# Feature-major input projections of a second transformer block become token-major pairs of seven block products, turned by TensorE

### Which function is being tuned?

```python
def diff_attention(q, k, v, lam, bias_tab):
    B, S = q.shape[0], q.shape[1]
    nq = S // Q_BLOCK
    scale = DIFF_QK_DIM ** -0.5
    qb = q.reshape(B, nq, Q_BLOCK, 2, DIFF_HEADS, DIFF_QK_DIM).transpose(1, 0, 2, 3, 4, 5)
    kpos = jnp.arange(S, dtype=jnp.int32)

    def one_block(args):
        qblk, i = args
        qpos = i * Q_BLOCK + jnp.arange(Q_BLOCK, dtype=jnp.int32)
        bias = bias_tab[t5_bucket(kpos[None, :] - qpos[:, None])]
        bias = jnp.transpose(bias, (2, 0, 1)).astype(jnp.float32)
        s = jnp.einsum('bqmhd,bkmhd->bmhqk', qblk, k,
                       preferred_element_type=jnp.float32) * scale + bias
        p = jax.nn.softmax(s, axis=-1)
        w = p[:, 0] - lam * p[:, 1]
        return jnp.einsum('bhqk,bkhe->bqhe', w.astype(v.dtype), v)

    out = lax.map(one_block, (qb, jnp.arange(nq, dtype=jnp.int32)))
    return out.transpose(1, 0, 2, 3, 4).reshape(B, S, DIFF_HEADS, DIFF_V_DIM)

def memory_attention(q, mk, mv):
    s = jnp.einsum('bshd,bmhd->bhsm', q, mk,
                   preferred_element_type=jnp.float32) * (MEM_HEAD_DIM ** -0.5)
    p = jax.nn.softmax(s, axis=-1)
    return jnp.einsum('bhsm,bmhd->bshd', p.astype(mv.dtype), mv)

def mixer_layer(x, mem, layer_idx, g_norm, w_in, lam_p, w_mem_kv, g_mem,
                w_br_diff, w_br_dil, w_br_mem, w_out, rel_bias):
    B, S, _ = x.shape
    h = rmsnorm(x, g_norm)
    z = jnp.einsum('bsd,dn->bsn', h, w_in)
    splits = np.cumsum(IN_SIZES)[:-1].tolist()
    dq, dk, dv, dg, lq, lk, lv, lg, mq, mg, mgate = jnp.split(z, splits, axis=-1)

    lam_init = 0.8 - 0.6 * math.exp(-0.3 * layer_idx)
    lp = lam_p.astype(jnp.float32)
    lam = jnp.exp(jnp.dot(lp[0], lp[1])) - jnp.exp(jnp.dot(lp[2], lp[3])) + lam_init
    o_a = diff_attention(dq.reshape(B, S, 2, DIFF_HEADS, DIFF_QK_DIM),
                         dk.reshape(B, S, 2, DIFF_HEADS, DIFF_QK_DIM),
                         dv.reshape(B, S, DIFF_HEADS, DIFF_V_DIM),
                         lam, rel_bias[:, :DIFF_HEADS])
    o_a = rmsnorm(o_a) * (1.0 - lam_init)
    y_a = jnp.einsum('bse,ed->bsd', o_a.reshape(B, S, DIFF_WIDTH) * jax.nn.silu(dg), w_br_diff)

    lq = lq.reshape(B, S, N_DIL_GROUPS, DIL_HEADS, DIL_HEAD_DIM)
    lk = lk.reshape(B, S, N_DIL_GROUPS, DIL_HEADS, DIL_HEAD_DIM)
    lv = lv.reshape(B, S, N_DIL_GROUPS, DIL_HEADS, DIL_HEAD_DIM)
    outs, lses = [], []
    for g, (window, dilation) in enumerate(DIL_GROUPS):
        c0 = DIFF_HEADS + g * DIL_HEADS
        o_g, lse_g = dilated_group(lq[:, :, g], lk[:, :, g], lv[:, :, g], window, dilation,
                                   rel_bias[:, c0:c0 + DIL_HEADS])
        outs.append(o_g.astype(jnp.float32))
        lses.append(lse_g)
    wts = jax.nn.softmax(jnp.stack(lses, axis=0), axis=0)
    o_b = jnp.einsum('gbsh,gbshe->bshe', wts, jnp.stack(outs, axis=0)).astype(x.dtype)
    y_b = jnp.einsum('bse,ed->bsd', o_b.reshape(B, S, DIL_WIDTH) * jax.nn.silu(lg), w_br_dil)

    mem_n = rmsnorm(mem, g_mem)
    kv = jnp.einsum('bmd,dn->bmn', mem_n, w_mem_kv).reshape(B, mem.shape[1], 2, MEM_HEADS, MEM_HEAD_DIM)
    o_m = memory_attention(mq.reshape(B, S, MEM_HEADS, MEM_HEAD_DIM), kv[:, :, 0], kv[:, :, 1])
    y_m = jnp.einsum('bse,ed->bsd', o_m.reshape(B, S, MEM_WIDTH) * jax.nn.silu(mg), w_br_mem)

    gates = jax.nn.sigmoid(mgate).reshape(B, S, N_BRANCH, D_MODEL)
    merged = gates[:, :, 0] * y_a + gates[:, :, 1] * y_b + gates[:, :, 2] * y_m
    return x + jnp.einsum('bsd,de->bse', merged, w_out)

def second_block(x, mem, g_norm, w_in, diff_lambda, w_mem_kv, g_mem,
              w_br_diff, w_br_dil, w_br_mem, w_out, rel_bias, g_final):
    for l in range(DEPTH):
        x = mixer_layer(x, mem, l, g_norm[l], w_in[l], diff_lambda[l], w_mem_kv[l], g_mem[l],
                        w_br_diff[l], w_br_dil[l], w_br_mem[l], w_out[l], rel_bias)
    return rmsnorm(x, g_final)
```

### Which lines change?

Chunks 0 to 3 and 8 to 13 become pairs, and 18 is paired with 19. Their outputs come out token-major in two staging buffers (18 in `dgt`), and TensorE turns them in tiles of 128 x 128 during a later pair ("qk0 t0" is the pair of chunk 0, token tile 0); ScalarE copies the turned tiles to `dqk`, `lqk` and `mqT`. The diff heads, one to a chunk before, now stand two to a pair in three pairs; the combination of the diff outputs for `br_diff` (`combine_x(DIFF_PAIR)`) moves from chunk 19 to the end of the pair of 18. The plain forms of `product` and `take` go.

```diff
     w = [("w_in", c) for c in range(26)]
-    plan = [(w[c], None, None) for c in (4, 5, 6, 7, 0, 1, 2, 3)]
-    plan += [(w[8 + h], ("diff", h), None) for h in range(7)] + [(w[15], None, None)]
+    plan = [(w[c], None, None) for c in (4, 5, 6, 7, 0, 1)]
+    plan += [(w[2], None, "qk0 t0"), (w[3], None, "qk0 t1"), (w[8], None, "qk2"), (w[9], ("diff", 0), None)]
+    plan += [(w[10], ("diff", 1), "qk8 t0"), (w[11], ("diff", 2), "qk8 t1")]
+    plan += [(w[12], ("diff", 3), "qk10 t0"), (w[13], ("diff", 4), "qk10 t1")]
+    plan += [(w[14], ("diff", 5), "qk12 t0"), (w[15], ("diff", 6), "qk12 t1")]
     plan += [(w[16], ("diff", 7), None), (w[17], None, None), (w[20], ("dil", 0), None), (w[21], None, "diff")]
-    plan += [(w[18], ("dil", 1), None), (w[19], ("dil", 2), None), (("br_diff", 0), ("dil", 3), None),
+    plan += [(w[18], ("dil", 1), None), (w[19], ("dil", 2), None), (("br_diff", 0), ("dil", 3), "mq"),
              (("br_diff", 1), None, None)]
     plan += [(w[22], ("mem", 0), "dil"), (w[23], ("mem", 1), None), (("br_dil", 0), ("mem", 2), None),
              (w[24], ("mem", 3), None), (w[25], None, "mem"), (("br_mem", 0), None, None),
 
 PLAN = layer_plan()
 PAIRS = [i for i, (c, _, _) in enumerate(PLAN)
-         if c == ("br_diff", 0) or (c[0] == "w_in" and c[1] in (4, 6, 14, 16, 20, 22, 24))]
-HALVES = [4 if c[0] in ("br_dil", "br_mem") or i in PAIRS else 3 if i - 1 in PAIRS else 2
-          for i, (c, _, _) in enumerate(PLAN)]
+         if c == ("br_diff", 0) or (c[0] == "w_in" and c[1] % 2 == 0)]
+HALVES = [3 if i - 1 in PAIRS else 2 if c[0] == "w_out" else 4 for i, (c, _, _) in enumerate(PLAN)]
 LASTS = len(PLAN) - 2
 VALUES, GATE = 0, 2
 ORDER = [(VALUES, 0), (VALUES, 2), (GATE, 0), (GATE, 2)]
 MAPS = dict(diff=2, mem=1)
 TURNS = dict(diff=1, dil=2, mem=1)
 JOB_SCALE = dict(diff=DQ ** -0.5, dil=HD ** -0.5, mem=HD ** -0.5)
-TILES = dict(diff=KD, dil=LH, mem=MH, merged=KD)
+TILES = dict(diff=KD, dil=LH, mem=MH, merged=KD, qk2=KD, mq=MH)
...
+        staged = [carve(arena, 14336, TT, D), carve(arena, 14336 + TT * D, TT, D)]
+        staged_of = {0: staged[1], 2: staged[0], 8: staged[1], 10: staged[0], 12: staged[1], 18: dgt}
...
-        tanh_parts = (S3[:, 0, :], PT3[:, 1, :], PT3[:, 2, :], S3[:, 1, :])
+        def tanh_part(c, j):
+
+            if c == 18:
+                return dgt[:, j - 1, CW:]
+            return (S3[:, 0, :], PT3[:, 1, :], PT3[:, 2, :], S3[:, 1, :])[j]
+
...
+            if c in (0, 2, 8, 10, 12) and i != DIFF_PAIR:
+                return [staged_of[c][:, t, cc * CW:(cc + 1) * CW] for t in range(TT) for cc in range(2)]
+            if c == 18:
+                return [d for t in range(TT) for d in (dgt[:, t, 0:CW], mgt[:, t, :])]
...
+        def turned_tiles(after):
+
+            if after in gate_of:
+                return [([gate_of[after][:, t, k * P:(k + 1) * P] for k in (2 * c, 2 * c + 1) for t in range(TT)],
+                         turned_of[after][:, 2 * c:2 * c + 2, :]) for c in range(TILES[after] // 2)]
+            if after == "mq":
+                return [([dgt[:, t, k * P:(k + 1) * P] for k in range(MH)], mqT[:, :, t * P:(t + 1) * P])
+                        for t in range(TT)]
+            c, to = staged_chunk(after), dqk if staged_chunk(after) < 4 else lqk
+            f = 4 * (c if c < 4 else c - 8)
+            tiles = (0, 1) if after == "qk2" else (int(after[-1]),)
+            return [([staged_of[c][:, t, k * P:(k + 1) * P] for k in range(k0, k0 + 4)],
+                     to[:, f + k0:f + k0 + 4, t * P:(t + 1) * P]) for t in tiles for k0 in (0, 4)]
+
+        def staged_chunk(after):
+
+            return 18 if after == "mq" else int(after[2:].split()[0])
+
+        def wait_after(pe, l, after):
+
+            if after in gate_of:
+                pe.wait_ge(sem(f"{after}_ready2"), (TT + 1) * (l + 1) if after == "diff" else l + 1)
+            else:
+                i = chunk_of("w_in", staged_chunk(after))
+                done = 2 if after.endswith("t0") else 4
+                pe.wait_ge(sem("pair_out"), 4 * (l * (len(PAIRS) - 1) + PAIRS.index(i) - 1) + done)
 
...
-                last = dict(diff=chunk_of("w_in", 3), dil=chunk_of("w_in", 17), mem=chunk_of("w_in", 18))[kind]
                 if h == 0:
-                    wait_taken(pe, l, last)
+                    last = dict(diff="qk2", dil="qk12 t1", mem="mq")[kind]
+                    pe.wait_ge(sem("turn_read"), turns(l, last) + TILES[last] // 2)
+                    if kind == "dil":
+                        wait_taken(pe, l, chunk_of("w_in", 17))
                     if kind == "mem":
...
-            def product(l, i, half, k0=0, k1=KD):
-                (name, c), s, n = PLAN[i][0], i % CRINGS, AT[i, half]
-                if half == 0 and k0 == 0:
+            def product(l, i, half):
+                name, s, n = PLAN[i][0][0], i % CRINGS, AT[i, half]
+                if half == 0:
                     wait_chunk(pe, l, i)
-                if k0 == 0:
-                    pe.wait_ge(taken_of(l, n), products(l, n) // 2 + 1)
-                bank = ps[:, bank_at(l, n), :]
-                w = cslots[s]
-                if by_feature(name, c):
-                    for u in range(2):
-                        f = 2 * half + u
-                        for k in range(KD):
-                            m = nc.tensor.matmul(bank[:, u * T:(u + 1) * T], w[:, k, f * P:(f + 1) * P], xT[:, k, :],
-                                                 start=(k == 0), stop=(k == KD - 1))
-                elif name in ("br_dil", "br_mem"):
-                    x_, w = (obT if name == "br_dil" else omT), cslots_wide[s]
-                    t, cc = half // 2, half % 2
-                    for k in range(KD // 2):
-                        m = nc.tensor.matmul(bank, x_[:, k, t * P:(t + 1) * P], w[:, k, cc * CW:(cc + 1) * CW],
-                                             start=(k == 0), stop=(k == KD // 2 - 1))
-                else:
-                    for k in range(k0, k1):
-                        m = nc.tensor.matmul(bank, xT[:, k, half * P:(half + 1) * P], w[:, k, :],
-                                             start=(k == 0), stop=(k == KD - 1))
-                if k1 == KD:
-                    m.then_inc(sem("bank_full"), 1)
+                pe.wait_ge(taken_of(l, n), products(l, n) // 2 + 1)
+                x_, w = (obT if name == "br_dil" else omT), cslots_wide[s]
+                t, cc = half // 2, half % 2
+                for k in range(KD // 2):
+                    m = nc.tensor.matmul(ps[:, bank_at(l, n), :], x_[:, k, t * P:(t + 1) * P],
+                                         w[:, k, cc * CW:(cc + 1) * CW], start=(k == 0), stop=(k == KD // 2 - 1))
+                m.then_inc(sem("bank_full"), 1)
 
...
             def turn_after(l, after):
-                pe.wait_ge(sem(f"{after}_ready2"), (TT + 1) * (l + 1) if after == "diff" else l + 1)
-                turn_tiles([[gate_of[after][:, t, k * P:(k + 1) * P] for k in (2 * c, 2 * c + 1)
-                             for t in range(TT)] for c in range(TILES[after] // 2)])
+                wait_after(pe, l, after)
+                turn_tiles([src for src, _ in turned_tiles(after)])
...
-                    scores(l, *job1, job_n + 1)
+                    scores(l, *job1, job_n + bool(job0))
                 pair_product(l, i, 3)
                 pair_product(l, i, 4)
                 if job1:
-                    turn(l, *job1, job_n + 1)
+                    turn(l, *job1, job_n + bool(job0))
                 if after1:
                     turn_after(l, after1)
                 pair_product(l, i, 5)
                 if job1:
-                    values(l, *job1, job_n + 1)
+                    values(l, *job1, job_n + bool(job0))
                 pair_product(l, i, 6)
                 return job_n + (1 if job0 else 0) + (1 if job1 else 0)
...
-                if c == 6 or (c == 16 and which % 2):
-                    nc.scalar.activation(tanh_parts[j], part, ACT.Tanh, scale=0.5).then_inc(sem("tanh_ready"), 1)
+                if c == 6 or (c in (16, 18) and which % 2):
+                    nc.scalar.activation(tanh_part(c, j), part, ACT.Tanh, scale=0.5).then_inc(sem("tanh_ready"), 1)
...
+                if after0:
+                    take_after(after0)
                 if job0 and job0[0] == "diff":
                     square_head(l, job0[1], job_n)
-                if after0:
-                    take_after(after0)
                 if job1:
-                    exps(l, *job1, job_n + 1)
+                    exps(l, *job1, job_n + bool(job0))
                 copy_product(l, i, 3, o22)
...
+                if job1 and job1[0] == "diff":
+                    square_head(l, job1[1], job_n + bool(job0))
...
-                    if c == 6 or (c == 16 and which % 2):
-                        wait_tanh()
+                    if c == 6 or (c in (16, 18) and which % 2):
+                        wait_tanh(5 if (c, j) == (18, 1) else 1)
```

(41 more changed lines are left out.)

### What does the profiler show before the change?

How to read it: one execution, slowest core, us unless ns; L and a number is a source line. 1 busy time by engine, 2 the same in 40 slices (tenths; PEclk the granted TensorE clock), 3 DMA queues, 4 the chain that set the end, 5 groups by cost and what they waited for, 6 DMA issues and landing times.

```text
span 2078.3 us, 35046 instructions
## 1 busy us (share of the span) xinstructions
PE 1822.0 (88%) x15030; PEld 1208.6 (58%) x15030; DVE 756.2 (36%) x1288; ACT 385.1 (19%) x889; POOL 127.6 (6%) x186
## 2 busy tenths in 40 slices
PE   8998776777699877766769999999999999999998
PEld 4756455455557555554554588746554588746553
DVE  5651111111144111111105503473757503474656
ACT  4511011011022101100112112222221112222121
POOL 1200000000000000000001401200221001200000
PEclk9999988988899989889989999999999999999999
DMA  8599999999999999999998863443646563443331
GB/s 334 177 365 415 419 421 420 420 420 420 420 397 378 420 420 421 420 420 420 420 419 311 178 202 129 135 162 122 172 154 210 118 206 127 137 153 130 132 122 61
DMA packets 155639, 588.62 MB, mean 283 GB/s; under 512 B 16468, under 2 KB 34260, under 8 KB 106456
## 3 DMA queue, kind: packets, MB, share of 16 engines
q1 hardware_dynamic: 146936, 567.45, 70.9%
q0 software_dynamic: 8544, 18.89, 3.7%
HBM read 577.90 MB, written 8.39 MB: 282 GB/s over the span
## 4 chain that ended last, share of the span: by engine, by line
PE 62%; DMA 17%; SPq 12%; DVE 6%; issue 2%; ACT 1%; DVEq 0%; ACTq 0%
PE ps L640 17%; DMA ring<-in_moe_w_dram 16%; PE ps L607 15%; SPq L1397 8%; PE ps L1677 5%; SPq L1406 4%; PE ps L1657 3%; PE ps L1712 3%; PE ps L613 2%; PE ps L584 1%; PE ps L1968 1%; PE ps L617 1%; PE ps L523 1%; PE ps L557 1%; PE ps L1732 1%
## 5 line engine op out<-in xcount | busy, mean ns | idle before, releaser
L1677 PE MATMUL ps<-ring,xT 128*32 128x128 f32 x8192 | 302.8, 306 | 177.9 <-DMA ring<-in_moe_w_dram 171.9
L1677 PEld LDWEIGHTS ps<-ring,xT 128*32 128x32 f32 x8192 | 262.9, 121 | 243.7 <-DMA ring<-in_moe_w_dram 186.1
L607 PE MATMUL ps<-xT,ring 128*128 128x256 f32 x1408 | 310.1, 380 | 0.0
L607 PEld LDWEIGHTS ps<-xT,ring 128*128 128x128 f32 x1408 | 265.3, 190 | 39.7 <-issue 4.9
L2394 DVE TENSOR_TENSOR arena<-arena,ps 128x256 f32<-128x256 f32 x32 | 13.5, 421 | 558.3 <-ACT arena L2062 558.3
L1089 DVE TENSOR_TENSOR ring<-ring 128x2048 f32<-128x2048 f32 x64 | 146.7, 2292 | 15.6 <-PE ps L640 6.9
L640 PE MATMUL ps<-ring,xT 128*128 128x512 f32 x336 | 151.1, 594 | 0.5 <-ACT xT L774 0.5
L1712 PE MATMUL ps<-arena 128*32 128x512 f32 x768 | 120.1, 607 | 31.6 <-DVE arena L2394 31.6
L1330 POOL DMA_DIRECT2D ring<-gap_bias x160 | 96.4, 672 | 796.9 <-DMA ring<-in_w_in_dram 475.4
L1657 PE MATMUL ps<-arena,x_tm 128*128 128x128 f32 x1024 | 137.3, 291 | 0.0
L1657 PEld LDWEIGHTS ps<-arena,x_tm 128*128 128x128 f32 x1024 | 128.9, 205 | 10.8 <-issue 10.7
(11 more groups left out here) (316 smaller groups left out, 2003.0 us busy)
## 6 DMA issues: line engine op xcount, KB each, us to landing
ring<-in_moe_w_dram SPq DMA_DIRECT2D x287, 1024.0 KB, 26.1
arena<-in_moe_w_dram SPq DMA_DIRECT2D x89, 1024.0 KB, 26.8
ring<-in_w_in_dram SPq DMA_DIRECT2D x44, 2048.0 KB, 8.5
ring<-in_w_in_dram SPq DMA_DIRECT2D x16, 1024.0 KB, 12.1
ring<-in_w_br_diff_dram SPq DMA_DIRECT2D x4, 2048.0 KB, 10.5
ring<-in_w_out_dram SPq DMA_DIRECT2D x4, 2048.0 KB, 8.0
arena<-in_moe_w_dram SPq DMA_DIRECT2D x14, 512.0 KB, 15.6
ring<-in_w_mem_kv_dram SPq DMA_DIRECT2D x3, 2048.0 KB, 18.9
```

The lines of the kernel that those rows point to most:

```text
L607: m = nc.tensor.matmul(bank[:, u * T:(u + 1) * T], w[:, k, f * P:(f + 1) * P], xT[:, k, :], start=(k == 0), stop=(k == KD - 1))
L1677: m = nc.tensor.matmul(ps[SL * q:SL * q + SL, g % 2, s * P:(s + 1) * P], xs[:, g % 2, k, s * SL:(s + 1) * SL], w[:, c0:c0 + 2 * P - 1:2], ...
```

### What were the times without the change?

| | before |
|---|---|
| median of 3 runs | 2079.07 us (2078.0 to 2079.63) |
| span of the profiled execution | 2078.3 us |
| TensorE matmul busy | 1822.0 us, 88% of the span |
| VectorE busy | 756.2 us, 36% |
| ScalarE busy | 385.1 us, 19% |

### What was predicted before the run?

TensorE was taken to bound the second block. Chunks 8 to 15 at 132 or 133 us against 125, chunks 0 to 3 saving 5, 18 and 19 saving 2, diff combination costing 4: about 4 slower a layer, 2086 us, range 2066 to 2097.

### Did it help?

Change in run time: +2.0%.

The changed kernel takes 2120.51 us (median of 4, 2119.09 to 2120.73) against 2079.35 us before (median of 4, 2078.0 to 2079.98): ratio 1.020, 95% interval 1.0188 to 1.0212. It is 41 us slower; 7 us slower and at most 18 was forecast.

A forecast was written before the change was run, and what follows sets the result against it.

The forecast's parts named there:

- VectorE's order inside a pair: Second block, pairs: VectorE's serial order of work was expected to eat the 24 us of TensorE time gained.
- The direction: Whole kernel: slower, given chance 0.50; faster 0.32, within 0.2% 0.18.
- 34 us a pair: Pairs with two diff heads, three a layer: estimated 34 us each, 1.4 more than before.
- The second turn: Two-head pair: TensorE's turn of the second head was put about 2.4 us late, behind VectorE's weighting.
- The stops for turned banks: Turns of three banks in a row in a pair: some 0.3 us each.
- The sum of products, heads and turns: Pair with two heads: these alone were put at about 30.6 us.
- Chunks 8 and 9: Their pair in each layer of the second block: gains nothing.
- Chunks 0 to 3: As pairs in the second block: save 5 us a layer.
- the weights arrive ahead of their use: Second block: TensorE is the limit, working nearly without a gap; DMA queues and VectorE deliver ahead of it.
- Chunks 18 and 19, br_diff: The pair saves 2 us a layer; the combination of the diff outputs, now behind it, costs about 4.
- The gain itself: Six pairs a layer: 43 us less of products, 19 us more of turns, leaving 24 us of TensorE time.
- The way to the other side: VectorE's lateness hides behind the products: 24 us less some 8 of bank waits, about 2063 us; faster had chance 0.32.

### Why was the prediction wrong?

It forecast 2086 us, slower by 7, because VectorE's order inside a pair would eat the gain of seven block products for eight. The measured time is 2120.51 us, slower by 41. The direction and the mechanism hold; one term was mis-sized by a factor of four, the cost of a pair that carries two diff heads.

**Main cause.** A pair of seven products that carries two diff heads takes 38.4 us on average, and two plain chunks with a head each took 32.8. Each layer had six such chunks and one pair with one head among chunks 8 to 15; now it has three pairs with two heads and one with one. The six pairs of both layers cost 34 us of the 41; the pair of 8 and 9 costs another 12 against the old pair of 14 and 15 with its one head, and the other stages give back 5. VectorE has 9.2 us of weight combinations and the weightings of both heads in one serial order. TensorE therefore waits 3.9 us before it can turn the second head's weights (the second turn), and then works at a lower clock. Moving that weighting ahead of the fourth combination, with all work kept, brought the kernel from 41 to 8 us above the one before (2085.81 against 2078.0). Putting two heads into one old pair of the kernel before, with only the places of the heads changed, made that pair 36.4 and 37.3 us instead of 26.6 and the kernel 15 us slower. Leaving out the new transposes in the same pairs left the kernel 40 us above the one before.

**The step that failed: "34 us a pair".** The prediction put such a pair at 34 us, 1.4 over the old way; it took 38.4, 5.6 over. Its parts:

- The second turn was put 2.4 us late. TensorE was idle 3.9 us. In VectorE's chain from the first head's weighting to the second (18.4 us), 16.2 us are work and 2.2 us are gaps between instructions, 0.15 us between one combination and the next. Which of this the 2.4 us had left out is not on record.
- The clock had no place in the sum. Behind the wait the granted clock was 0.62 over 3.6 us, and the stretch from the second turn to the pair's end took 11.2 us; it took 9.8 at 1.00, seen when the combinations were left out.
- The stops for turned banks were put at 0.3 us each. The idle time shown is 0.28 to 0.37, but from start to start such a stop cost about 0.6.
- The sum of products, heads and turns was put at 30.6 us. The trace gives 31.0, and with the three stops 32.8: this is what such a pair took with the weighting first and no combinations at all.

The Trainium skill, "VectorE: DVE Perf Modes", the section on the trn2 errata, gives a float32 add of two tensors (N + 151) / 0.96 ns, which is an estimate of 2.29 us for 2048 elements. The combinations are float32 subtractions of that size, and the trace agrees (2292 ns). So the work of one was sized rightly; the 0.15 us between two of them comes on top. In the program each waits for the one before it, but no run tries whether the gap comes from that.

The Trainium skill, "TensorE: Matmul & The Clock Gate", the section "What's actually happening", says that the gate passes half or all of the pulses, nothing between. The trace fits with it: product 5, which TensorE starts behind the second turn, took up to 5.3 us in the changed kernel instead of 3.6, and the 0.62 of a stretch is then a mix of 1.2 and 2.4 GHz.

**Chunks 8 and 9.** As a pair with one head they were to gain or lose nothing against a plain chunk and one with a head (13.8 and 16.4, together 30.2 us). The pair took 33.3 us in the first layer and 31.6 in the second. The turn of the head's weights waited 2.1 us in both; behind it product 5 took 5.27 us in the first and 3.60 in the second:

```profile
1257.08 0.72 PE L564 MATMUL ps<-consts,arena 128*128 128x128 f32 x4 [2.10 <-DVEq L1032]
1257.60 5.27 PE L668 MATMUL ps<-ring,xT 128*128 128x512 f32 x8
...
1746.76 0.66 PE L564 MATMUL ps<-consts,arena 128*128 128x128 f32 x4 [2.10 <-DVEq L1032]
1747.25 3.60 PE L668 MATMUL ps<-ring,xT 128*128 128x512 f32 x8
```

**Chunks 0 to 3** were to save 5 us a layer. They did in the second layer (5.0), but saved only 1.2 in the first. The prediction held that the weights arrive ahead of their use; here they did not. TensorE waited 3.1 us for the second chunk of the first pair, and product 1 ran slowly behind it (its timeline, three of the product's four matmuls, 4.54 us; the same three took 2.74 elsewhere):

```profile
1185.64 4.54 PE L668 MATMUL ps<-ring,arena 128*128 128x512 f32 x6 [3.08 <-DMA ring<-in_w_in_dram]
```

A pair needs both chunks 3.4 us after its start, a plain chunk leaves the second 13.8 us. This was read from the trace and not tried.

**Chunks 18 and 19, br_diff.** A saving of 2 and a loss of about 4 a layer were forecast; 3.5 and 4.3 came. The loss is in part the combination of the diff outputs behind the pair: with it moved to where VectorE sat idle, br_diff took 30.8 us instead of 32.8.

**The gain itself.** 43 us of TensorE work less and 19 us of turns more was read rightly from the rows, but it is not there to collect: even with VectorE's order mended in both places the kernel takes 2083.75 us, 0.22% above before. In a two-head pair 3.6 us of products are saved and 16 tiles cost 1.75, which leaves 1.85 us. The three stops of TensorE take 1.8 us of it back: with VectorE's combinations left out and the weighting first, such a pair took 32.8 us, the length of the two chunks before.

**The way to the other side**, VectorE hidden behind the products, about 2063 us, did not come up: the best order tried, with all work kept, gave 2083.75 us.

### What carries over to other kernels?

Saving matmuls by a scheme that gives the work to another engine pays only while that engine's chain up to each hand-over is shorter than TensorE's: VectorE was busy 44% of the span and yet 3.9 us late at one hand-over in each pair with two heads. Count its instructions from start to start, in program order, up to the one that TensorE waits for, and put what is needed first ahead of what is needed later; here that order alone was worth 33 us. It did not make the change pay, so price the hand-overs too: read from start to start, each short stop of TensorE cost about 0.6 us where the profile shows 0.3 to 0.5 us idle, and three of them took the gain of a pair. A wait of microseconds can besides be followed by a stretch at the lower clock.

### What did the runs show of the hardware?

The cost of a wait was not its length. Behind waits of 3.9 to 4.2 us the stretch to the pair's end took 11.2 us on average, 1.4 us more than at the full clock. Behind one of 5.3 us the granted clock was 0.62 over 6.5 us, and product 5 took 5.62 us (5.3 in the five other pairs) instead of 3.60. Two waits of the same length, 2.1 us, in the same place of two layers differed: product 5 took 5.27 us behind one, with a granted clock of 0.68, and 3.60 behind the other, at 1.00. With the combinations of the two-head pairs left out the two layers differed in the same way; with their turns left out product 5 took 5.29 us in both. What decides between the two was not tried.
